# One chunk of a depthwise convolution moved from VectorE to GpSimd

## The diff under test

GpSimd makes chunk 2: for each tap it scales the shifted input into one of two new buffers (`tap`) and adds that to `y` in a second instruction. VectorE makes chunks 3 and 4 in one interleaved pass, behind the second `mod_add`, and none of them between the first and the second. TensorE's mean sum takes its chunks in another order.

```diff
+        self.conv_pool = signal("conv_pool")
...
-                       diag=tiles(st, "diag", 2, 4 * P))
+                       diag=tiles(st, "diag", 2, 4 * P), tap=tiles(st, "tap", 2, T2))
...
 DW_DVE = ((0, 1), (2, 3), (4,))
 DW_PE = (5, 6, 7)
+DW_POOL = (2,)
...
         bank = take("mean")
-        order = (5, 6, 7, 0, 1, 2, 3, 4)
+        order = (5, 6, 0, 1, 2, 7, 3, 4)
         for i, n in enumerate(order):
-            pe.wait_ge(*(k.mix_act if n in DW_PE else k.mix_dve).at(("y", n)))
+            pe.wait_ge(*(k.mix_act if n in DW_PE else k.conv_pool if n in DW_POOL else k.mix_dve).at(("y", n)))
             ins = nc.tensor.matmul(bank, k.ones, c["y"][:, n, :], start=(i == 0), stop=(i == KD - 1))
...
         depthwise((0, 1), 27, CONV_W)
         mod_add(("dw", 5))
-        depthwise((2, 3), 0, CONV_W)
         mod_add(("dw", 6))
-        depthwise((4,), 0, CONV_W)
+        depthwise((3, 4), 0, CONV_W)
         mod_add(("dw", 7))
...
+    def depthwise():
+        c = k.cv
+        for n in DW_POOL:
+            out = c["y"][:, n, :].rearrange("p (s t) -> p s t", s=2)
+            pool.wait_ge(*k.mix_dve.at(("glu", n // 4)))
+            for j in range(CONV_W):
+                tap = c["tap"][:, j % 2, :].rearrange("p (s t) -> p s t", s=2)
+                if j > 2:
+                    pool.wait_ge(*k.conv_pool.at(("dw", n, j - 2)))
+                nc.gpsimd.tensor_scalar(tap if j else out, c["u"][:, n, :, j:j + S], k.vec("w_dw", j * KD + n),
+                                        None if j else k.vec("b_dw", n), ALU.mult, *([] if j else [ALU.add])).then_inc(
+                    *k.conv_pool.up(("tap", n, j)))
+                if j:
+                    pool.wait_ge(*k.conv_pool.at(("tap", n, j)))
+                    nc.gpsimd.tensor_tensor(out, out, tap, ALU.add).then_inc(
+                        *k.conv_pool.up(("y", n) if j == CONV_W - 1 else ("dw", n, j)))
...
     for g, free in ((0, "final"), (1, ("m", 3))):
         if g:
             at, n = CON["cos"]
+            depthwise()
             pool.wait_ge(*k.evac_dve.at(("x", ("m", 2), KD - 1)))
```

More of the change, by code:

```diff
@@ L337, in __init__ @@
             signal(n) for n in ("evac_act", "norm_act", "mod_act", "att_act", "mix_act"))
+        self.conv_pool = signal("conv_pool")
         self.evac_dve, self.norm_dve, self.mod_dve, self.att_dve, self.mix_dve = (
             signal(n) for n in ("evac_dve", "norm_dve", "mod_dve", "att_dve", "mix_dve"))
-        self.every = [s for s in (*self.raw_in, *self.bg_in, *self.x_in, self.con_in, self.vec_in, self.mem_in,
+        self.every = [s for s in (self.conv_pool, *self.raw_in, *self.bg_in, *self.x_in, self.con_in, self.vec_in, self.mem_in,
                                   self.ctx_in, self.pool_w_in, self.pool_inv_in, self.sgu_w_in, self.row_in,
```

## What the kernel has to compute

```python
def conformer_conv(h, w_pw1, b_pw1, w_dw, b_dw, ln_g, ln_b, w_pw2, b_pw2):
    """pointwise + GLU -> centred depthwise conv (width 31) -> LayerNorm -> swish -> pointwise. h [B,L,D]."""
    z = h @ w_pw1 + b_pw1
    a, gt = jnp.split(z, 2, axis=-1)
    u = a * jax.nn.sigmoid(gt)
    u = lax.conv_general_dilated(u, w_dw[:, None, :], window_strides=(1,),
                                 padding=[(CONV_PAD, CONV_PAD)],
                                 dimension_numbers=('NWC', 'WIO', 'NWC'),
                                 feature_group_count=D_MODEL) + b_dw
    u = jax.nn.silu(layer_norm(u, ln_g, ln_b))
    return u @ w_pw2 + b_pw2
```

## Baseline

| | before |
|---|---|
| time, median of 3 runs | 3797.28 us (3771.68 to 3806.85) |
| the profiled execution's own time | 3803.4 us |
| its span, first to last instruction | 3801.7 us |
| TensorE matmul busy | 3443.3 us (91%) |
| VectorE busy | 1923.1 us (51%) |
| ScalarE busy | 1522.1 us (40%) |
| GpSimd busy | 7.7 us (17 instructions) |
| chain that ended last | TensorE 79%, VectorE 13%, ScalarE 6% |

### Profiler output for the unedited kernel

The page is one execution under the profiler, slowest core; times in us unless marked ns, Lnnn a source line. Parts: engine busy times, 40 slices in busy tenths (PEclk is TensorE's granted clock), DMA queues, the critical chain, the costliest instruction groups (busy, mean ns, idle before and its releaser), DMA issues.

```text
span 3801.7 us, 46416 instructions
## 1 busy us (share of the span) xinstructions
PE 3443.3 (91%) x19092; PEld 2686.6 (71%) x19092; DVE 1923.1 (51%) x3388; ACT 1522.1 (40%) x2566; POOL 7.7 (0%) x17
## 2 busy tenths in 40 slices
PE   7899987899989988899988789999998999888799
PEld 5689975789975446677764367777656788753599
DVE  5648664447754434433347743344664433444455
ACT  4446553345543323323233533233553323333444
POOL 0000000000000000000000000000000000000000
PEclk9999988999998668899999899999999999986799
DMA  6665552365531102333421223433333333220254
GB/s 228 189 209 172 173 156 84 107 193 172 176 122 56 34 28 83 105 121 119 124 91 46 69 92 121 123 117 100 106 107 101 95 96 98 82 67 16 79 175 158
DMA packets 280323, 436.22 MB, mean 115 GB/s; under 512 B 14672, under 2 KB 124240, under 8 KB 280112
## 3 DMA queue, kind: packets, MB, share of 16 engines
q1 hardware_dynamic: 278912, 428.80, 36.5%
q0 software_dynamic: 1200, 4.46, 0.4%
HBM read 432.16 MB, written 1.05 MB: 114 GB/s over the span
## 4 chain that ended last, share of the span: by engine, by line
PE 79%; DVE 13%; ACT 6%; issue 2%; DMA 0%; SPq 0%; ACTq 0%; DVEq 0%
PE bank L627 19%; PE bank L629 18%; PE bank L628 18%; PE bank L947 2%; PE bank L572 2%; PE bank L903 2%; PE bank L901 2%; PE bank L667 2%; DVE wlo_t L1676 2%; PE bank L685 2%; ACT whi_t L1043 1%; PE bank L621 1%; PE bank L622 1%; PE bank L623 1%; PE bank L886 1%
## 5 line engine op out<-in xcount | busy, mean ns | idle before, releaser
L1676 DVE TENSOR_TENSOR wlo_t<-raw_t,whi_t 128x1024 fp32r<-128x1024 f32 (+2 forms) x640 | 753.7, 1187 | 1251.9 <-ACT whi_t L1043 1250.8
L1043 ACT ACTIVATE whi_t<-raw_t 128x1024 fp32r<-128x1024 f32 (+2 forms) x640 | 653.2, 1027 | 1305.6 <-PE bank L629 1246.4
L627 PE MATMUL bank<-xn_hi,whi_t 128*128 128x256 f32 (+1 forms) x2720 | 922.6, 339 | 52.6 <-DVE wlo_t L1676 22.5
L628 PE MATMUL bank<-xn_lo,whi_t 128*128 128x256 f32 (+1 forms) x2720 | 906.9, 333 | 0.0
L629 PE MATMUL bank<-xn_hi,wlo_t 128*128 128x256 f32 (+1 forms) x2720 | 906.6, 333 | 0.0
L627 PEld LDWEIGHTS bank<-xn_hi,whi_t 128*128 128x128 f32 x2720 | 528.0, 194 | 130.6 <-issue 48.2
L628 PEld LDWEIGHTS bank<-xn_lo,whi_t 128*128 128x128 f32 x2720 | 528.0, 194 | 49.9 <-issue 2.2
L629 PEld LDWEIGHTS bank<-xn_hi,wlo_t 128*128 128x128 f32 x2720 | 527.0, 194 | 49.1
L627 PE MATMUL bank<-mlp_hi,whi_t 128*128 128x512 f32 (+1 forms) x1024 | 374.2, 365 | 0.0
L629 PE MATMUL bank<-mlp_hi,wlo_t 128*128 128x512 f32 (+1 forms) x1024 | 371.4, 363 | 0.0
L628 PE MATMUL bank<-mlp_lo,whi_t 128*128 128x512 f32 (+1 forms) x1024 | 371.4, 363 | 0.0
(11 more groups left out here) (389 smaller groups left out, 4587.9 us busy)
## 6 DMA issues: line engine op xcount, KB each, us to landing
bg_t<-in_w_mod SPq DMA_DIRECT2D x192, 512.0 KB, 3.7
raw_t<-in_w_mlp_in SPq DMA_DIRECT2D x128, 512.0 KB, 3.7
raw_t<-in_w_mlp_out SPq DMA_DIRECT2D x128, 512.0 KB, 3.9
raw_t<-in_ffn_w_up SPq DMA_DIRECT2D x80, 512.0 KB, 4.5
raw_t<-in_gla_w_in SPq DMA_DIRECT2D x48, 512.0 KB, 3.8
raw_t<-in_ffn_w_down SPq DMA_DIRECT2D x44, 512.0 KB, 4.2
raw_t<-in_xattn_wkv SPq DMA_DIRECT2D x32, 512.0 KB, 4.4
raw_t<-in_od_w_in SPq DMA_DIRECT2D x24, 512.0 KB, 3.9
```

What stands on the lines that cost most here:

```text
L627: nc.tensor.matmul(out, hi[:, kk - k0, col], x_hi, start=start, stop=False)
L628: nc.tensor.matmul(out, hi[:, kk - k0, col], x_lo, start=False, stop=False)
L1043: nc.scalar.activation(k.pair[s % NPAIR][0][:, 0:size], k.raw[s % NRAW][:, 0:size], ACT.Copy).then_inc(*k.w_hi.up(s))
L1676: nc.vector.tensor_tensor(lo, k.raw[s % NRAW][:, 0:size], hi.bitcast(F32), ALU.subtract).then_inc(*k.w_lo.up(s))
```

## On the chip

Change in run time: +0.83%.

The changed kernel takes 3821.35 us (median of 7 runs, 3808.9 to 3831.7) against 3787.36 us for the kernel before in its 7 runs. The ratio is 1.0083 with a 95% interval of 1.005 to 1.0117: slower by 0.8%.

What follows compares the result with a forecast made beforehand. VectorE was taken to bound the kernel until the convolution's matmuls begin at 2039 us, then TensorE through the mean sum. 3797 + 4 (modulation sum) + 37 (GpSimd) = 3838 us, range 3798 to 3866 us.

Steps and rivals of the forecast that it cites:

- the term for GpSimd: Beside VectorE's taps before 2039 us: GpSimd's 31 scalings and 30 additions contend for SBUF reads, costing VectorE plus 37 us.
- the term for the modulation sum: Sum after TensorE's chunk 6, now ahead of remaining taps: VectorE waits until 2097.23 us, the mean ends later, plus 4 us.
- The chunk taken away saves nothing: VectorE's dropped convolution chunk gains no time, since TensorE was the later engine there.
- The strongest way to no slowdown: Beside VectorE's taps: GpSimd's reads cost VectorE nothing, leaving only plus 4 us, 3801 us, within the runs' scatter.

## Looking back

### Why the prediction was right

The direction, the mechanism and the range were right: 3838 us was forecast, 3798 to 3866, and 3821 was measured; 41 us slower than before, and 34 were measured. The point was 17 us high: before's median came out 10 us lower in more runs, the term for GpSimd was 9 us too large, and the term for the modulation sum 2 us too small. The forecast gave slower by over 1% a chance of 0.50 and within 1% one of 0.47; the measured 0.8% is the second.

The main cause of the measured slowdown: GpSimd's instructions read SBUF beside VectorE's tap steps, and both engines lose time to each other. Between its two GLUs VectorE is the chain; there six taps went from 3.97 to 6.85 us, and the stretch from 46.9 to 74.5 us. By the chain's rows the taps lost 24.8 of these 27.7 us, the second GLU 1.5, one weight cut 1.1 and the two steps that begin a chunk 0.3. With GpSimd's 61 instructions replaced by as many fills that read nothing (chunk 2 is then left out), the same stretch took 47.5 us and the kernel 0.9987 of before (0.9963 to 1.0011). The fills also do no arithmetic; that it is the reading and not the arithmetic is argued, not shown.

**"VectorE loses about 37 us, all on the chain."** The mechanism was right, the size was not: it measured 27.7 us. The forecast let VectorE lose to each GpSimd instruction what that instruction would take on VectorE, 540 or 686 ns, and put all 61 into the stretch. Two things differ. Each pair of scaling and addition cost more, 1.38 us against the forecast's 1.2. But GpSimd takes some 3.4 us and more for a pair, so only 40 of the 61 fell into the stretch; the other 21 ran behind it, most of them while VectorE waited for TensorE. The first error hid a part of the second, and that is luck. The timeline of GpSimd, and then that of VectorE, in the kernel after show one addition and the scaling behind it (start us, us, instruction):

```profile
2034.01 1.37 POOL L2572 TENSOR_TENSOR y<-y,tap 128x512 f32<-128x512 f32 x1
2035.36 2.00 POOL L2567 TENSOR_SCALAR tap<-u_pad,vec_t 128x512 f32<-128x512 f32 x1
```

```profile
2034.18 1.75 DVE L2361 SCALAR_TENSOR_TENSOR y<-u_pad,vec_t,y 128x512 f32<-128x512 f32 x1
...
2035.85 1.83 DVE L2361 SCALAR_TENSOR_TENSOR y<-u_pad,vec_t,y 128x512 f32<-128x512 f32 x2
```

The tap that begins 0.17 us after GpSimd's addition takes 1.75 us, where a tap alone takes 0.74; it is held until about when the addition ends. The next two, beside the scaling, take 1.83 us together, where two alone take some 1.4, and the scaling itself takes 2.00 us. Three taps for each GpSimd pair of 3.4 us: that is the rhythm of the stretch between the weight cuts.

The Trainium skill, SBUF — State Buffer, "Who interferes with whom", states that a VectorE instruction with two SBUF inputs contends with a GpSimd instruction that reads SBUF and not with one that only writes it. The runs agree for the tap steps: 6.85 us for six beside the reading instructions, 3.97 beside the fills.

**"Plus 4 us, because the modulation sum makes VectorE wait a second time."** Right in kind, and 5.6 us in size, from the second GLU to the end of the mean. VectorE waited 28.51 us more for TensorE's transpose and ended its taps 41.0 us after that transpose, as forecast. What the forecast missed came after. It added two matmuls of 0.44 us for two chunks, but a chunk takes two: the mean's 16 matmuls sum eight chunks. And TensorE had waited 4.0 us for VectorE, by its timeline in the kernel after (start us, us, instruction and the idle time before it):

```profile
2149.04 3.34 PE L958 MATMUL bank<-y,con_t 128*128 128x512 f32 x4 [3.98 <-DVE y L2361]
```

The last four matmuls took 3.34 us instead of 4 x 0.44 = 1.77. The busy times of the kernel after by engine, with TensorE's granted clock behind the fifth bracket, show why:

```profile
2139.00:2142.00 3.00, 2.92 (x14) 1.32 (x15) 3.00 (x6) 0.02 (x1) 0.00 (x0) 1.00 0.66 201
2142.00:2149.00 7.00, 3.06 (x8) 1.04 (x6) 7.00 (x12) 0.00 (x0) 0.00 (x0) 1.00 0.20 64
2149.00:2152.40 3.40, 3.36 (x6) 1.37 (x6) 0.90 (x3) 0.00 (x0) 0.00 (x0) 0.58 0.00 0
```

The granted clock was 1.00 in the 7 us that hold the wait and 0.58 on average in the 3.4 us behind it, near the lower of the two levels (1.2 of 2.4 GHz). With only the order of VectorE's work put back (chunks 3 and 4 ahead of that modulation sum), TensorE did not wait, the mean's 16 matmuls took 7.06 us as before, and the way from the second GLU to the end of the mean fell from 102.3 to 96.7 us, that of before.

**"The chunk taken away saves nothing."** Right. With GpSimd's reads gone and the order put back, VectorE did a chunk less, and the way from the first GLU to the end of the mean took 143.9 us against 143.6 before; the kernel's ratio to before was 0.9987 (0.9952 to 1.0022).

**"The strongest way to no slowdown: GpSimd's reads cost VectorE nothing."** It did not come about while GpSimd ran beside VectorE's taps. It did where VectorE had nothing to do: with GpSimd begun after the second GLU, its instructions ahead of chunks 3 and 4, some 40, cost the chain nothing, and the some 21 beside those chunks cost 15.5 us. That kernel took 1.0027 of before (1.0002 to 1.0052): less was lost, and nothing won.

### What to carry to other kernels

Before work is moved off an engine, look in the chain of waits for where that engine ends last: here VectorE was the chain only while it made chunks it kept, and the chunk it gave away was hidden behind TensorE. Moving elementwise work to GpSimd is not free for VectorE: price it by the GpSimd instructions that read SBUF while VectorE's two-input steps are on the chain, about 1.4 us for each scaling and addition of 128 x 512 fp32 here, and place them where VectorE waits. Here even that could win nothing, since the chunk given away was not on the chain. And when a step is taken out of an engine's program, look at which waits on other engines now stand back to back.

### What the runs showed of the hardware that was not expected

- On GpSimd the scaling by a per-partition factor (one tensor input) is slower than the addition (two tensor inputs). In the run with GpSimd begun later, GpSimd's timeline beside an idle VectorE shows 1.56 us against 1.27 us for 128 x 512 fp32:

```profile
2063.32 1.56 POOL L2567 TENSOR_SCALAR tap<-u_pad,vec_t 128x512 f32<-128x512 f32 x1
2064.96 1.27 POOL L2572 TENSOR_TENSOR y<-y,tap 128x512 f32<-128x512 f32 x1
```

- GpSimd loses too, and sometimes it alone. VectorE's weight cut of 128 x 1024, two SBUF inputs as well, kept its time in all but one of seven cases beside GpSimd (1.13 us on the chain, as before; the one took 2.21), while a scaling that ran beside one took 3.05 us; from the timeline of the kernel after:

```profile
2007.09 3.05 POOL L2567 TENSOR_SCALAR tap<-u_pad,vec_t 128x512 f32<-128x512 f32 x1
2007.58 1.21 DVE L1678 TENSOR_TENSOR wlo_t<-raw_t,whi_t 128x1024 fp32r<-128x1024 f32 x1
```

- Fills by GpSimd, which read nothing, left the two-input taps alone but not the one-input step that begins a chunk: two of these took 1.52 us on the chain beside the fills, 0.92 before. Why is open.
